# Convolution inputs and q of a hybrid encoder trunk: weights standing and tokens moving, in place of tokens standing and weights moving

### What does this kernel compute?

```python
z = h @ even_w_in                      # h = rmsnorm(x), 1024 -> 6 x 512
q, fz, iv, g, ga, gg = split(z)
# HGRN2: gate from fz, value iv, query q, output gate g
qc = chunks(q) * (A_KEY ** -0.5)
# Conformer: depthwise, 31 taps back in time, 512 channels
u = ga * sigmoid(gg)
y = conv(u, conv_w) + conv_b
```

### Which lines change?

ga, gg and q become whole products with the weights standing. The new `turned` loads a 128x128 block of the landed float32 weights as the standing operand and moves the tokens over it: 158 of them (30 ahead and the own 128, `TAIL`) for ga and gg, the own 128 for q. The result has channels on partitions, so the 12 transposes go, and so do the splits of the four units of ga and gg. GpSimd's `x_own` becomes `x_tail` with 158 columns and moves ahead of the two root operations. Since tokens now lie along the free dimension, their norm factor is a row: GpSimd makes a diagonal of half the roots, TensorE spreads it over the partitions by two products with `ones` (L726, L727 of the new code), and VectorE copies it to `root_row`. VectorE takes ga, gg and q out of the banks with that factor (`tail_scaled` and one operation for q), ScalarE runs one tanh over 632 columns, VectorE one product. A slot of ga or gg now frees on "used" instead of "split"; of the later units a few swap slots 2 and 5.

```diff
-    c("ga gg", "aa")
-    c("q g XQ00 XQ01", "a")
+    c("ga gg", "vv")
+    c("q", "v")
+    c("g XQ00 XQ01", "a")
...
-WHOLE = ("q", "g", "EO0", "EO1")
+WHOLE = ("ga", "gg", "q", "g", "EO0", "EO1")
...
+            def turned(name, i, channel_tiles, tokens, width):
+                ch, at, bank, tiles = begin(name, i, None)
+                for c_at, c in enumerate(channel_tiles):
+                    for u, n, k in tiles:
+                        if c_at == n == 0:
+                            wait_landed(pe, u)
+                        mm = nc.tensor.matmul(bank[:, c_at * width:(c_at + 1) * width], home(u)[:, n, c * P:c * P + P],
+                                              tokens(k), start=k == 0, stop=k == KT - 1)
+                        if n == UNITS[u][0] - 1 and c == channel_tiles[-1]:
+                            count_release(mm, at, u, k == KT - 1)
...
-            gemm("ga", 0, x_group(2))
-            gemm("ga", 1, x_group(3))
-            gemm("gg", 0, x_group(2))
-            gemm("gg", 1, x_group(3))
             pe.wait_ge(s("own_ready"), 1)
-            direct("q", 0, own_tokens, fold=False)
+            for i in range(2):
+                turned("ga", i, (2 * i, 2 * i + 1), tail_tokens, TAIL)
...
+            for i in range(2):
+                turned("gg", i, (2 * i, 2 * i + 1), tail_tokens, TAIL)
+            turned("q", 0, range(HEADS), own_tokens, P)
             gemm("iv", 0, x_group(0))
             pe.wait_ge(s("ident_landed"), 16)
-            for i in range(2):
-                pe.wait_ge(s("u_ready"), i + 1)
-                for c in range(CT):
-                    mm = transpose(aux_ps[i][:, c * P:c * P + P], u_tok[:, i, c * P:c * P + P])
-                mm.then_inc(s("ut_ps"), 1)
...
-            wait_taken(pe, "q")
-            pe.wait_ge(s("ut_taken"), 2)
-            for h in range(HEADS):
-                mm = transpose(aux_ps[0][:, h * P:h * P + P], q_tok[:, h * P:h * P + P])
-            mm.then_inc(s("qt_ps"), 1)
...
+            def tail_scaled(dst, name):
+
+                for i in range(2):
+                    bank = wait_done(dve, name, i)
+                    tt(dst[:, 2 * i:2 * i + 2], bank[:, 0:2 * TAIL].rearrange("p (c t) -> p c t", t=TAIL),
+                       root_over(2, 0, TAIL), ALU.mult).then_inc(taken_by["v"], 1)
...
             step(tt(every, every, row_over_groups(lb), ALU.max))
+            dve.wait_ge(s("root_ps"), 1)
+            step(nc.vector.tensor_copy(root_row, aux_ps[0][:, 0:TAIL]))
             lo_through("iv", 0)
             settle()
+            tail_scaled(u_t, "ga")
+            lo_through("iv")
             dve.wait_ge(s("gate_scalar"), 2)
             tt(logf, logf, every, ALU.add).then_inc(s("logf_ready"), 1)
-            lo_through("iv")
-            conv_unit(0)
-            conv_unit(1)
+            tail_scaled(conv_gates, "gg")
...
             pool.wait_ge(s("xt_lo_ready"), KT)
-            tt(x_own, xt_raw[:, :, OWN * P:SEQ], tile_columns(V_MIX, KT, P), ALU.mult).then_inc(s("own_ready"), 1)
+            tt(x_tail, xt_raw[:, :, SEQ - TAIL:SEQ], tile_columns(V_MIX, KT, TAIL), ALU.mult).then_inc(s("own_ready"), 1)
+            token_roots(0)
+            token_roots(1)
```

More of the change, by code:

```diff
@@ L45 @@
 PAD = B_KW - 1
+TAIL = PAD + P
 C_QH, C_KVH, C_HD = 16, 4, 64
@@ L354, in trunk_kernel @@
         o_mix = carve(3 * N, N)
[L355 to L358, removed]
+        lb_rows = carve(6144, 3, N)
+        b_t, k_t, qe_t, q_t, state, score = (carve(6144 + n * N, HEADS, P) for n in range(6))
+        conv_gates = carve(6144 + 4 * N, CT, TAIL)
+        root_row = carve(6144 + 4 * N + CT * TAIL, TAIL)
+        u_t = carve(6144 + 6 * N, CT, TAIL)
+        x_tail = carve(6144 + 6 * N + CT * TAIL, KT, TAIL)
         gate_row, conv_mix = carve(6144 + 8 * N, N), carve(6144 + 9 * N, N)
@@ L659, in own_tokens, with tail_tokens @@
             def own_tokens(k):
-                return x_own[:, k]
+                return x_tail[:, k, PAD:TAIL]
+            def tail_tokens(k):
+                return x_tail[:, k]
             def both(k):
@@ L756, in level @@
                 if n < 0:
-                    pe.wait_ge(s("qt_ready"), 1)
+                    wait_taken(pe, "q")
                 else:
@@ L1182, in mem_hi @@
                          scale=column(V_MEM + k)).then_inc(s("mem_hi_ready"), 1)
-            def conv_input(i):
-                copy(u_half[:, i], wait_done(act, "ga", i)[:, :], scale=x_half[:, 2 + i:3 + i]).then_inc(taken_by["a"], 1)
-            def conv_gate(i):
-                bank = wait_done(act, "gg", i)
-                nc.scalar.activation(u_tok[:, i], bank[:, :], ACT.Tanh, scale=x_half[:, 2 + i:3 + i]).then_inc(taken_by["a"], 1)
             act.wait_ge(s("x_root"), 1)
             gate_input(0)
-            hi_through("ga")
             gate_input(1)
@@ L1230, in _ @@
             step(nc.scalar.activation(logf, logf, ACT.Exp, scale=-1.0))
-            hi_through("iv", 0)
+            hi_through("iv")
             settle()
             nc.scalar.activation(logf, logf, ACT.Ln, bias=1.0).then_inc(s("gate_scalar"), 1)
-            hi_through("iv")
-            conv_gate(0)
-            conv_gate(1)
+            wait_taken(act, "gg", 1)
+            nc.scalar.activation(conv_gates, conv_gates, ACT.Tanh).then_inc(s("conv_gated"), 1)
             act.wait_ge(s("t_ready"), 1)
             nc.scalar.activation(key, key, ACT.Tanh, scale=-0.5).then_inc(s("gate_scalar"), 1)
-            copy(q_tok[:, :], wait_done(act, "q")[:, :], scale=q_scale).then_inc(taken_by["a"], 1)
             def value(g):
@@ L1255, in _ @@
             act.wait_ge(s("bt_ready"), 1)
+            act.wait_ge(s("key_ready"), 1)
             nc.scalar.activation(qe_t, b_t, ACT.Exp).then_inc(s("qe_exp"), 1)
@@ L1260, in _ @@
             copy(k_t, by_head(aux_ps[3][:, :])).then_inc(s("kt_ready"), 1)
-            act.wait_ge(s("qt_ps"), 1)
-            copy(q_t, by_head(aux_ps[0][:, :])).then_inc(s("qt_ready"), 1)
             decay(0)
@@ L1614, in mem_lo, with root_over @@
                 ins.then_inc(s("mem_lo_ready"), 1)
-            def conv_unit(i):
-                wait_taken(dve, "gg", i)
-                stt(u_tok[:, i], u_tok[:, i], 1.0, u_half[:, i], ALU.add, ALU.mult).then_inc(s("u_ready"), 1)
+            def root_over(tiles, first, end):
+                return root_row[:, first:end].unsqueeze(1).to_broadcast([P, tiles, end - first])
+            def tail_scaled(dst, name):
[3 more added lines that the diff above has]
+                       root_over(2, 0, TAIL), ALU.mult).then_inc(taken_by["v"], 1)
             every = scratch[:, :, :]
@@ L2006, in _, with token_roots @@
             settle()
-            for half in range(2):
+            def token_roots(half):
                 c = slice(2 * half, 2 * half + 2)
```

38 lines of the change are left out of this document (18 added, 20 removed).

### What did one profiled run look like?

One profiled execution on the slowest core, in us unless ns is written; L12 is line 12 of the kernel. 1 busy time (PEld: TensorE's weight loads), 2 busy tenths in 40 slices (PEclk: granted clock), 3 DMA queues, 4 the chain that ended last, 5 costly groups with the idle time before them and its releaser, 6 DMA issues.

```text
span 487.3 us, 7598 instructions; the slowest of 8 cores (482.2 to 487.3 us)
## 1 busy us (share of the span) xinstructions
PE 446.3 (92%) x2599; PEld 328.3 (67%) x2599; DVE 260.1 (53%) x386; ACT 226.8 (47%) x327; POOL 26.2 (5%) x29
## 2 busy tenths in 40 slices
PE   0999799999989999999999999997599999999993
PEld 0888558669987478887888888663354585666662
DVE  1736869999987285588999989303110101101001
ACT  3657497563424357558977867212402321211100
POOL 0002000321201000000000100001000000000000
PEclk9999899999999999999999999997599999999998
DMA  6999927007999999898999858999999979999992
GB/s 181 342 332 344 330 102 259 8 0 202 293 330 320 353 337 341 317 315 287 306 328 344 308 172 245 325 340 348 348 344 348 330 227 311 330 341 344 349 342 73
DMA packets 21685, 138.83 MB, mean 285 GB/s; under 512 B 2440, under 2 KB 3208, under 8 KB 5904
## 3 DMA queue, kind: packets, MB, share of 16 engines
q1 hardware_dynamic: 21648, 138.34, 85.0%
HBM read 138.07 MB, written 0.26 MB: 284 GB/s over the span
## 4 chain that ended last, share of the span: by engine, by line
PE 75%; DMA 8%; DVE 5%; issue 5%; ACT 5%; SPq 1%; POOL 0%; DVEq 0%; ACTq 0%; POOLq 0%
PE gemm_ps L625 14%; PE gemm_ps L606 12%; PE gemm_ps L608 12%; PE gemm_ps L607 11%; DMA w_raw<-in_stream 6%; PE gemm_ps L629 6%; PE aux_ps L561 5%; PE aux_ps L966 2%; PE gemm_ps L643 2%; PE aux_ps L931 1%; PE aux_ps L765 1%; PE gemm_ps L602 1%; DMA xt_raw<-in_x_feat 1%; PE gemm_ps L601 1%; PE gemm_ps L603 1%
## 5 line engine op out<-in xcount | busy, mean ns | idle before, releaser
L453 DVE TENSOR_TENSOR w_lo<-w_raw,w_hi 128x2048 fp32r<-128x2048 f32 (+2 forms) x36 | 74.7, 2079 | 23.4 <-ACT w_hi L444 22.2
L444 ACT ACTIVATE w_hi<-w_raw 128x2048 fp32r<-128x2048 f32 (+2 forms) x36 | 62.7, 1746 | 6.4 <-PE gemm_ps L608 4.7
L453 DVE TENSOR_TENSOR w_lo<-w_extra,w_hi 128x2048 fp32r<-128x2048 f32 (+1 forms) x25 | 57.2, 2289 | 7.3 <-ACT w_hi L444 7.2
L606 PE MATMUL gemm_ps<-w_hi,xt_hi 128*128 128x512 f32 x96 | 40.8, 425 | 15.8 <-DVE w_lo L453 15.8
L606 PE MATMUL gemm_ps<-w_hi,a_hi 128*128 128x512 f32 x120 | 48.7, 405 | 0.3 <-DVE a_lo L1774 0.3
L444 ACT ACTIVATE w_hi<-w_extra 128x2048 fp32r<-128x2048 f32 (+1 forms) x25 | 46.7, 1882 | 3.0 <-PE gemm_ps L608 2.9
L608 PE MATMUL gemm_ps<-w_hi,a_lo 128*128 128x512 f32 x120 | 47.0, 392 | 0.0
L607 PE MATMUL gemm_ps<-w_lo,a_hi 128*128 128x512 f32 x120 | 46.8, 390 | 0.0
L607 PE MATMUL gemm_ps<-w_lo,xt_hi 128*128 128x512 f32 x96 | 38.9, 405 | 0.0
L608 PE MATMUL gemm_ps<-w_hi,xt_lo 128*128 128x512 f32 x96 | 38.8, 404 | 0.0
L1658 DVE SCALAR_TENSOR_TENSOR conv_y<-arena,vec,conv_y 128x128 f32<-128x128 f32 x120 | 33.6, 352 | 0.0
(11 more groups left out here) (233 smaller groups left out, 763.4 us busy)
## 6 DMA issues: line engine op xcount, KB each, us to landing
w_raw<-in_stream SPq DMA_DIRECT2D x60, 1024.0 KB, 12.6
w_extra<-in_stream SPq DMA_DIRECT2D x36, 1024.0 KB, 11.2
w_pairs<-in_stream SPq DMA_DIRECT2D x24, 1024.0 KB, 18.6
w_raw<-in_stream SPq DMA_DIRECT2D x5, 512.0 KB, 10.7
arena<-in_x_tok SPq DMA_DIRECT2D x2, 1024.0 KB, 17.0
xt_raw<-in_x_feat SPq DMA_DIRECT2D x3, 512.0 KB, 10.8
mem_tok<-in_mem SPq DMA_DIRECT2D x1, 1024.0 KB, 17.7
w_extra<-in_stream SPq DMA_DIRECT2D x2, 512.0 KB, 20.1
```

The source lines that it names most:

```text
L444: nc.scalar.activation(w_hi[:, pair, 0:kt], home(u)[:, 0:kt], ACT.Copy).then_inc(w_hi_ready, 1)
L453: nc.vector.tensor_tensor(w_lo[:, pair, 0:kt], home(u)[:, 0:kt], w_hi[:, pair, 0:kt].bitcast(F32), ALU.subtract).then_inc(w_lo_ready, 1)
L606: nc.tensor.matmul(o, hi(k), w_hi[:, slot, n], start=first, stop=False)
```

### How long did it take before?

| | us |
|---|---|
| median of 3 runs | 490.18 |
| the runs | 489.18, 490.18, 506.73 |
| time of the profiled execution | 488.81 |
| its span on the slowest core (core 6) | 487.3 |
| spans of the eight cores | 482.2 to 487.3 |
| busy on core 6: PE, PEld | 446.3, 328.3 |
| busy: DVE, ACT, POOL | 260.1, 226.8, 26.2 |

### What was expected?

TensorE, 92% busy, was taken to pace the kernel, with later transfers tied to it. Gain 4.9 - 2.0 = 2.9 us: 488.8 - 2.9 = 485.9, with the median 1.4 above, 487.3; 8 in 10 between 484.0 and 491.0.

### Did it help?

The kernel needs nearly the same time, 0.49% less.

| | before | after |
|---|---|---|
| median, all runs of the comparison (14 each), us | 489.14 | 487.36 |
| time of the profiled execution | 488.81 | 484.90 |
| spans of the eight cores | 482.2 to 487.3 | 477.1 to 483.4 |
| ratio after to before, with its 95% interval | | 0.9951 [0.9933, 0.9968] |

By the ratio the change gains some 2.4 us. Some executions of nearly every kernel are slowed by a lower clock on one die (3 of the 14 before, 5 of the 14 after); the ratios leave these out, the medians don't (without them they are 488.85 and 485.97), so where the two differ the ratio is the one to read.

A forecast was written before the change was run, and what follows sets the result against it.

The forecast's parts named there:

- The gate chain 6.0 us earlier: VectorE's first gate operation L1623 from 53.51 to 47.5: ScalarE's 0.9, 1.8 and 1.8, plus 1.5 for GpSimd's move.
- 0.273 us for a product of 158 columns: ga and gg on TensorE: 64 products, 17.5 us, ending at 54.0; price hidden up to 0.37 us a product.
- q's wait behind VectorE: q shares bank 0 with ga 0, which VectorE empties late; q opens at 60.0, TensorE stands from 54.0.
- The low clock costs 2.0: Half clock for about 4 us once q opens after TensorE's stand: 2.0 us, with 0 and 3.4 as ends.
- The mark 2.9 earlier: First decay product on TensorE (L725 before), at 84.28: gain 4.9 less 2.0 for the clock, so 81 to 82.
- All that follows shifts rigidly: A TensorE shift before 110 us moves everything behind it equally, as later transfers are tied to TensorE's progress.
- Costs nothing: Rival, clock at q: the low clock has no price, full gain of 4.9, time 485.3; chance 0.18.
- eaten: Rival: q and part of iv 0 at half clock for 9 to 10 us, gain 0, 490.2; chance 0.14.
- Low clock through q and iv 0: Rival: 12.6 us of work takes 12.6 more, 7.7 us slower, 497.9; chance 0.05.
- Weight loads: Rival: short products pay for their loads, q at 0.349 a product costs 4.0 more, 491.3; chance 0.07.
- No wait at q: Rival: VectorE's chain is faster, q follows gg at 54.0; 6.0 more gain, no low clock, 479.3; chance 0.04.
- gets slacker: VectorE at the taps: they start 5 us earlier, at 73.2 not 78.19, with TensorE only 2.9 earlier.

The follow-up runs named there:

- e5: Kernel before with only GpSimd's new order (x_own ahead of the two root operations): ratio to before 0.9973 [0.9943, 1.0003].
- e4: Changed kernel with GpSimd's order as before, x_tail behind the token roots: runs of 485.93 to 487.89 us.
- e3: Changed kernel with 16 more unused products of 158 columns between gg 0 and gg 1: ratio to before 0.9964 [0.9944, 0.9984].
- e1: Changed kernel with q's product in a bank of its own, so it doesn't wait for ga's: ratio to before 0.9907 [0.9884, 0.9931].
- e6: e2 with VectorE also emptying gg's and q's banks ahead of logf: 480.88 us; again 478.50 and 479.64, ratio to before 0.9784 [0.9678, 0.9889].
- e2: Changed kernel with VectorE emptying ga's banks ahead of the gate operations: ratio to before 0.9877 [0.9843, 0.9911].
- e7: e6 with the last sum of logf on GpSimd instead of VectorE: 480.62 and 481.64 us.
- e8: Changed kernel with three more VectorE operations of 632 columns ahead of the taps: 486.39 and 486.48 us.

### Why was the prediction right, and where it was not?

The ratio (2.4 us, forecast 2.9) agrees with the sum. That the time agrees to 0.1 us (487.36, forecast 487.3) is luck: the forecast added its gain to a median of 490.18, and over all 14 runs the median before is 489.14, from which the same gain gives 486.2. The terms, one by one, on the means:

- **The gate chain 6.0 us earlier:** 6.26. Within it the 1.5 credited to GpSimd's order was 1.95 in before (e5) and 1.55 in the changed kernel (e4).
- **0.273 us for a product of 158 columns:** 0.269. That this price is hidden: e3 put 4.3 us on top and lost nothing.
- **q's wait behind VectorE:** q opens 12.77 us behind the gate (60.0 - 47.5 = 12.5 forecast), released by L1617, as said. The stand was 6.0 to 8.6 us, mean 6.9, against 6.0. It is longest on the slowest core, where ga started at 32.91 instead of 36.2, while the gate was only 1 us earlier than forecast. The chain's price had been read well, TensorE's arrival less so: the forecast took it from core 6, where ga had started at 36.17 before, while it starts at 34.26 on the mean now.
- **The low clock costs 2.0:** 9.09 - 7.14 = 1.95, with 1.4 to 2.6 on single cores. Without the stand q took 7.31 from its first start to its last end (e1), behind it 9.3. The Trainium skill, TensorE: Matmul & The Clock Gate (Why this matters for your kernels), warns that a long idle time between bursts sends the clock back to half. This trace agrees, with 0.50 from 60 to 64.
- **The mark 2.9 earlier:** 2.82. The single row shows it only within the scatter (84.28 to 81.42, with cores from 78.9 to 82.2).
- **All that follows shifts rigidly:** mark 2.82, conv transposes 2.85 earlier, and the rest behind them is 339.4 to 341.5 us in every row of the table, also for e6, whose conv point is 11.3 us earlier than before's (342.4 in its first profile). So the shift is rigid to 1 or 2 us on the means, and single cores differ by more. Whether products or transfers bound that rest no run separates. That the wait at the transposes moves along held too (1.63, now 1.62).

**Where it was not right: two terms that aren't separate.** The prediction added the 1.5 us of GpSimd's move to the gain and took the clock's 2.0 off as a term of its own. By e4 the two hang together: with the order as before, the gate is 1.55 later as the sum has it, but ga starts late, the stand is short, q runs at full clock, and the mark is where it was (80.32 against 80.45). So in the changed kernel the move to 21 us was worth nothing at the mark. The sum still came out, because it described the one combination that was run; it would have been wrong for the kernel without the move. The slack that it gave VectorE was read for the change as made and fails further on (below). Of the details, the first `w_hi` of iv did wait 4.98 us for its DMA on core 7 but ended by 53.4, in the time it was given; 0.51 us stood ahead of L1628, for which I have no cause; and the row that it names L746 is L744.

**The rivals.** "Costs nothing" (485.3) and "eaten" (490.2) are both out by the mean clock cost of 1.95. "Low clock through q and iv 0" didn't occur: at 66 to 68 the clock is 1.00. Weight loads don't show (0.269 at 158 columns, and q's 64 records in 7.31 to 7.38 at full clock). "No wait at q" was given 479.3. It didn't happen, but e1 built it, and there the price was wrong: the mark gained 8.65 more, yet the times came to 481.64 to 483.94, since the prediction took the taps' slack for granted. It said that VectorE "gets slacker", which holds for the change as made and fails once TensorE is 8.6 us earlier. The 479.3 was reached only by e6 (478.50, 479.64 and 480.88), after VectorE's list was put in another order.

### What carries over to other kernels?

A freed dependency chain is worth what the next wait leaves of it: here 6.3 us on the gate became 2.8, since the products that had become short met a bank that VectorE emptied late. Where an engine must stand, ask what runs behind the stand and at which clock. Moving the idle time to a stretch that is hidden made up for a gate 1.55 us later (e4), and filling it brought the mark 0.6 us forward (e3). And after a wait of that kind is removed, look at once at the engine that had slack before: e1 and e2 gave back 4 of 8.6 us to VectorE, and changing the order of three operations there got it back.

### What I had not expected of the hardware

**VectorE held beside GpSimd.** An operation on four columns took 0.17 us alone and 1.8 to 2.2 us beside a GpSimd operation. Timelines of DVE: before (core 6), beside the GpSimd operation of the earlier trace rows, then e5 (core 2), where that operation had moved away:

```profile
39.06 1.79 DVE L1591 TENSOR_SCALAR stat<-stat 128x4 f32<-128x4 f32 x1 [0.66 <-POOL stat L2002]
```
```profile
36.36 0.17 DVE L1591 TENSOR_SCALAR stat<-stat 128x4 f32<-128x4 f32 x1 [0.66 <-POOL stat L2002]
```

In all three places (39.06 + 1.79 against 38.93 + 1.90; 38.94 + 2.18 against 38.81 + 2.29 in e4; e7) the one that started second ended with or just behind the first. The prediction had counted on the 1.5 us going with GpSimd's move, without a reason for them; these rows show a small operation held for the length of the other engine's. In e5 it also went the other way round. Timeline of DVE and POOL, core 2:

```profile
21.54 1.23 DVE L453 TENSOR_TENSOR w_lo<-w_raw,w_hi 128x1024 fp32r<-128x1024 f32 x1
...
21.69 2.83 POOL L2008 TENSOR_TENSOR arena<-xt_raw,vec 128x1024 f32<-128x1024 f32 x1 [20.40 <-DVE xt_lo L1574]
```

The VectorE operation had started 0.15 us before and kept its usual 1.23 us, and the one on GpSimd took 2.83 us instead of 1.90. The Trainium skill, SBUF — State Buffer (SBUF: two separate sides), describes the port pair that GpSimd shares with certain kinds of VectorE operation as an exclusive lock, kept by whichever started first for its whole instruction. These rows agree with that in both directions, though no run here varied the kind of operation by itself.

**The price of a stand doesn't simply grow with it.** By q to iv 0, 7.14 us at full clock, q lost nothing behind stands of up to 2.3 us (e3, e4), 1.6 us behind 2.5 and 3.5, 2.9 behind 4.0 (e3), and 1.4 to 2.6 behind 6.0 to 8.6 (after). In e8, with stands of 6.2 to 8.8 us, it lost 1.6 to 2.8. So the dearest stand was one of 4.0 us; what sets the price within these bounds stays open.
